# Inverting the delta rule's 128x128 triangles as two 64x64 halves and one corner

**Profile.** The page is one execution under the profiler, slowest core; times in us unless marked ns, Lnnn a source line. Parts: engine busy times, 40 slices in busy tenths (PEclk is TensorE's granted clock), DMA queues, the critical chain, the costliest instruction groups (busy, mean ns, idle before and its releaser), DMA issues. The chain is left out here.

```text
span 6261.5 us, 59049 instructions
## 1 busy us (share of the span) xinstructions
PE 5298.1 (85%) x22113; PEld 2981.8 (48%) x22113; DVE 1952.7 (31%) x3355; ACT 1365.2 (22%) x2114; POOL 737.8 (12%) x499
## 2 busy tenths in 40 slices
PE   6688898896989568799989768879788876999899
PEld 2264664742544344344434326577575642444344
DVE  5344343402620541211100144444432642111101
ACT  2122122101420540222200113223222420222200
POOL 0030230200010000000000013234220001000000
PEclk9898898898999779899999889889899998999999
DMA  3401000011011112111123111100110000111111
GB/s 78 77 6 32 25 8 27 18 44 26 1 52 41 35 47 62 34 40 37 37 84 102 57 39 34 39 26 14 39 31 7 1 14 28 38 39 37 39 37 49
DMA packets 301477, 231.89 MB, mean 37 GB/s; under 512 B 30211, under 2 KB 266550, under 8 KB 301238
## 3 DMA queue, kind: packets, MB, share of 16 engines
q1 hardware_dynamic: 301274, 228.95, 13.1%
HBM read 204.25 MB, written 24.67 MB: 37 GB/s over the span
## 5 line engine op out<-in xcount | busy, mean ns | idle before, releaser
L628 PE MATMUL psum<-ffn_in,up_slots 128*128 128x512 f32 x2816 | 1213.9, 594 | 65.9 <-DMA up_slots<-in_w_up_dram 41.6
L628 PEld LDWEIGHTS psum<-ffn_in,up_slots 128*128 128x128 f32 x2816 | 536.7, 191 | 743.0 <-issue 743.0
L665 DVE SCALAR_TENSOR_TENSOR conv<-u,conv_cols_a,conv 128x1024 f32<-128x1024 f32 x88 | 113.0, 1285 | 984.8 <-ACT conv L647 984.8
L442 PE MATMUL psum<-hidden,w_slots 128*128 128x512 f32 x704 | 305.1, 596 | 17.1 <-DMA w_slots<-in_w_down_dram 17.1
L2136 PE MATMUL psum<-hidden,w_slots 128*128 128x512 f32 x704 | 306.1, 596 | 10.7 <-DMA w_slots<-in_ffn_w_down_dram 10.7
L644 ACT ACTIVATE u<-psum 128x512 f32<-128x512 f32 x176 | 105.3, 598 | 894.0 <-PE psum L628 894.0
L2660 PE MATMUL psum<-h,w_slots 128*128 128x512 f32 (+1 forms) x576 | 224.4, 549 | 46.0 <-issue 43.8
L679 POOL TENSOR_TENSOR hidden<-conv 128x1024 f32 x44 | 103.1, 2342 | 1324.9 <-DVE conv L669 1324.9
L442 PEld LDWEIGHTS psum<-hidden,w_slots 128*128 128x128 f32 x704 | 134.7, 191 | 187.5 <-issue 169.6
L2136 PEld LDWEIGHTS psum<-hidden,w_slots 128*128 128x128 f32 x704 | 133.9, 191 | 177.5 <-issue 166.5
L1556 PE MATMUL psum<-x,w_slots 128*128 128x512 f32 x384 | 174.2, 617 | 35.0 <-issue 24.7
(11 more groups left out here) (543 smaller groups left out, 8505.4 us busy)
## 6 DMA issues: line engine op xcount, KB each, us to landing
mod_slots<-in_w_mod_dram SPq DMA_DIRECT2D x12, 2048.0 KB, 9.5
up_slots<-in_ffn_w_up_dram SPq DMA_DIRECT2D x44, 512.0 KB, 3.8
up_slots<-in_w_up_dram SPq DMA_DIRECT2D x44, 512.0 KB, 3.9
w_slots<-in_w_in_dram SPq DMA_DIRECT2D x38, 512.0 KB, 4.8
w_slots<-in_ffn_w_down_dram SPq DMA_DIRECT2D x8, 1408.0 KB, 12.6
w_slots<-in_w_down_dram SPq DMA_DIRECT2D x8, 1408.0 KB, 7.0
rows_in<-in_x_dram SPq DMA_DIRECT2D x16, 512.0 KB, 3.7
gate_w<-in_w_in_dram SPq DMA_DIRECT2D x16, 512.0 KB, 5.9
```

The lines of the kernel that those rows point to most:

```text
L442: last = nc.tensor.matmul(T.ps[2 * s + j][:, :], slots[:, s, k, :], rhs(k)[:, j * HALF:(j + 1) * HALF], start=(k == 0), stop=(k == kt - 1))
L628: last = nc.tensor.matmul(T.ps[b][:, :], slots[:, q, k, :], h[:, k, j * HALF:(j + 1) * HALF], start=(k == 0), stop=(k == KD - 1))
L665: nc.vector.scalar_tensor_tensor(out=conv[:, q, :], in0=u[:, q, first:first + S], scalar=conv_w[first][:, bass.ds(col, 1)], in1=conv[:, q, :],
```

**Timings so far.**

| what | value |
|---|---|
| median of 3 runs | 6264.05 us (6260.63 to 6269.35) |
| the profiled execution, its span | 6263.3 us, 6261.5 us |
| TensorE matmul, share of the span | 85% |
| VectorE, ScalarE, GpSimd, shares | 31%, 22%, 12% |
| inversion of one head, window 3852.80 to 3936.00 us: PE, DVE, ACT, POOL busy | 80.34, 37.22, 18.95, 38.74 of 83.20 us |
| granted TensorE clock in that window | 0.96 |
| L1905, ScalarE copy of a product, 128x512 (timeline) | 0.60 us |
| L1914, L1915, VectorE subtraction, 128x512 and 128x256 | 0.69, 0.42 us |
| L1861, GpSimd mask, 128x512 and 128x256 | 1.27, 0.73 us |
| idle time of VectorE before L2800 in the stage that prepares | 7.35 us |

**Task.**

```python
lower = jnp.einsum("bhnid,bhnjd->bhnij", k_beta, k) * decay_strict
eye = jnp.eye(C, dtype=jnp.float32)
t_inv = lax.linalg.triangular_solve(lower + eye, jnp.broadcast_to(eye, lower.shape),
                                    left_side=True, lower=True, unit_diagonal=True)
u = t_inv @ (v * beta[..., None])
w = t_inv @ (k_beta * jnp.exp(g_cum)[..., None])
```

**Change tried.**

`invert_halves` replaces `invert_blocks` for these heads. The two 64x64 triangles on a tile's diagonal are packed as 64 columns: the upper triangle on partitions 0 to 63, the lower on 64 to 127. Five levels join blocks up to 64, each product done as two of 64x64x64, one on the lower and one on the upper partitions. The corner, which ties the two halves, is then worked out by two products, for the transpose alone, and the whole inverse is put together in a tile of its own. The groups are of 5 tiles. The stage that prepares packs the halves with the decay multiplied in, and turns the first inverse by halves.

```diff
+def invert_halves(nc, T, lt, inv, inv_t, xs, lm, groups, levels, level_mask, join=None):
+    levels = list(levels)
+    nl, ng = len(levels), len(groups)
+    keep_inv = nl if join else nl - 1
+    LO, HI = slice(0, CH), slice(CH, P)
+    def bank(b, cnt):
+        return T.ps[b][:, 0:cnt * CH].rearrange("p (q n) -> p q n", q=cnt)
+    with stage(nc, "joined", "x_made", "x_kept", "y_made", "yt_made", "inv_made", "inv_t_made", "corner_x", "corner_kept", "corner_y",
+               "diag_kept", "cleared", "corner_done") as (
+            block, joined, x_made, x_kept, y_made, yt_made, inv_made, inv_t_made, corner_x, corner_kept, corner_y, diag_kept, cleared,
+            corner_done):
+        @block.gpsimd
+        def _(pool):
+            for i, k in enumerate(levels):
+                for g, (u0, cnt, d) in enumerate(groups):
+                    if i >= 1:
+                        pool.wait_ge(x_made, (i - 1) * ng + g + 1)
+                    nc.gpsimd.tensor_tensor(lm[:, u0:u0 + cnt, :], lt[:, u0:u0 + cnt, :], level_mask(k, d).to_broadcast([P, cnt, CH]),
+                                            ALU.mult).then_inc(joined, 1)
+        @block.tensor
+        def _(pe):
+            def halves(out, at, lhs, rhs, u):
+                for half in (LO, HI):
+                    last = nc.tensor.matmul(T.ps[out][half, at * CH:(at + 1) * CH], lhs[half, u, :], rhs[half, u, :], start=True, stop=True)
+                return last
+            for i in range(nl):
+                for g in range(ng + 1):
+                    if g < ng:
+                        st, (u0, cnt, _) = i * ng + g, groups[g]
+                        pe.wait_ge(joined, st + 1)
+                        if st >= 2:
+                            pe.wait_ge(x_kept, st - 1)
+                        if i >= 1:
+                            pe.wait_ge(inv_made, st - ng + 1)
+                        for q in range(cnt):
+                            last = halves(st % 2, q, lm, inv, u0 + q)
+                        last.then_inc(x_made, 1)
+                    if g >= 1:
+                        st, (u0, cnt, _) = i * ng + g - 1, groups[g - 1]
+                        pe.wait_ge(x_kept, st + 1)
+                        if st >= 2:
+                            pe.wait_ge(inv_t_made, st - 1)
+                        if i >= 1:
+                            pe.wait_ge(inv_t_made, st - ng + 1)
+                        if i < keep_inv:
+                            if st >= 2:
+                                pe.wait_ge(inv_made, st - 1)
+                            for q in range(cnt):
+                                last = halves(2 + st % 2, q, inv_t, xs, u0 + q)
+                            last.then_inc(y_made, 1)
+                        for q in range(cnt):
+                            last = halves(4 + st % 2, q, xs, inv_t, u0 + q)
+                        last.then_inc(yt_made, 1)
+            if join:
+                lt_full = join[0]
+                n = ng // 2
+                for i in range(n):
+                    u0, cnt, _ = groups[i]
+                    pe.wait_ge(inv_made, (nl - 1) * ng + n + i + 1)
+                    for q in range(cnt):
+                        nc.tensor.matmul(T.ps[6 + i][HI, q * CH:(q + 1) * CH], lt_full[LO, u0 + q, HI], inv[LO, u0 + q, :], start=True,
+                                         stop=True)
+                        last = nc.tensor.matmul(T.ps[6 + i][LO, q * CH:(q + 1) * CH], lt_full[HI, NTC + u0 + q, LO],
+                                                inv[HI, NTC + u0 + q, :], start=True, stop=True)
+                    last.then_inc(corner_x, 1)
+                for i in range(n):
+                    u0, cnt, _ = groups[i]
+                    pe.wait_ge(corner_kept, i + 1)
+                    pe.wait_ge(inv_t_made, (nl - 1) * ng + n + i + 1)
+                    for q in range(cnt):
+                        nc.tensor.matmul(T.ps[i][LO, q * CH:(q + 1) * CH], xs[HI, u0 + q, :], inv_t[HI, u0 + q, :], start=True, stop=True)
+                        last = nc.tensor.matmul(T.ps[i][HI, q * CH:(q + 1) * CH], xs[LO, u0 + q, :], inv_t[LO, NTC + u0 + q, :],
+                                                start=True, stop=True)
+                    last.then_inc(corner_y, 1)
+        @block.scalar
+        def _(act):
+            for st in range(nl * ng):
+                u0, cnt, _ = groups[st % ng]
+                act.wait_ge(x_made, st + 1)
+                if st >= ng:
+                    act.wait_ge(yt_made, st - ng + 1)
+                nc.scalar.activation(xs[:, u0:u0 + cnt, :], bank(st % 2, cnt), ACT.Copy).then_inc(x_kept, 1)
+            if join:
+                full = join[1]
+                act.wait_ge(yt_made, nl * ng)
+                for i in range(ng // 2):
+                    u0, cnt, _ = groups[i]
+                    act.wait_ge(corner_x, i + 1)
+                    nc.scalar.activation(xs[:, u0:u0 + cnt, :], bank(6 + i, cnt), ACT.Copy).then_inc(corner_kept, 1)
+                for g, (u0, cnt, d) in enumerate(groups):
+                    act.wait_ge(inv_t_made, (nl - 1) * ng + g + 1)
+                    nc.scalar.activation(full[LO, u0:u0 + cnt, LO], inv_t[LO, u0:u0 + cnt, :], ACT.Copy).then_inc(diag_kept, 1)
+                for i in range(ng // 2):
+                    u0, cnt, _ = groups[i]
+                    act.wait_ge(corner_y, i + 1)
+                    nc.scalar.activation(full[LO, u0:u0 + cnt, HI], T.ps[i][LO, 0:cnt * CH].rearrange("p (q n) -> p q n", q=cnt), ACT.Copy,
+                                         scale=-1.0).then_inc(corner_done, 1)
+        @block.vector
+        def _(dve):
+            if join:
+                nc.vector.memset(join[1][HI, 0:NTC, LO], 0.0).then_inc(cleared, 1)
+                nc.vector.memset(join[1][LO, NTC:GUNITS, HI], 0.0).then_inc(cleared, 1)
+            for st in range(nl * ng):
+                u0, cnt, _ = groups[st % ng]
+                us = slice(u0, u0 + cnt)
+                dve.wait_ge(yt_made, st + 1)
+                if st < keep_inv * ng:
+                    nc.vector.tensor_tensor(inv[:, us, :], inv[:, us, :], bank(2 + st % 2, cnt), ALU.subtract).then_inc(inv_made, 1)
+                nc.vector.tensor_tensor(inv_t[:, us, :], inv_t[:, us, :], bank(4 + st % 2, cnt), ALU.subtract).then_inc(inv_t_made, 1)
+            if join:
+                full = join[1]
+                for g, (u0, cnt, d) in enumerate(groups):
+                    dve.wait_ge(inv_t_made, (nl - 1) * ng + g + 1)
+                    nc.vector.tensor_copy(full[HI, u0:u0 + cnt, HI], inv_t[HI, u0:u0 + cnt, :]).then_inc(diag_kept, 1)
+                for i in range(ng // 2):
+                    u0, cnt, _ = groups[i]
+                    dve.wait_ge(corner_y, i + 1)
+                    nc.vector.tensor_scalar(full[HI, NTC + u0:NTC + u0 + cnt, LO],
+                                            T.ps[i][HI, 0:cnt * CH].rearrange("p (q n) -> p q n", q=cnt), -1.0, None, ALU.mult
+                                            ).then_inc(corner_done, 1)
...
-GGROUPS = [(d * NTC + g, min(4, NTC - g), d) for d in range(DIRS) for g in range(0, NTC, 4)]
+GGROUPS = [(d * NTC + g, 5, d) for d in range(DIRS) for g in (0, 5)]
...
-                inv_t = solve.enter_context(sbuf(nc, "gdn_inv_t", [P, GUNITS, P]))
+                whole = solve.enter_context(sbuf(nc, "gdn_inverse", [P, GUNITS, P]))
                 with ExitStack() as tmp:
-                    inv = tmp.enter_context(sbuf(nc, "gdn_inv", [P, GUNITS, P]))
-                    gdn_prepare(nc, T, A, n, slots, eps, cols, q_dec, end_decay, lt, intra, k_tm, v, inv, inv_t, h)
-                    xs = tmp.enter_context(sbuf(nc, "gdn_x", [P, GUNITS, P]))
-                    lm = tmp.enter_context(sbuf(nc, "gdn_lm", [P, GUNITS, P]))
-                    invert_blocks(nc, T, lt, inv, inv_t, xs, lm, GGROUPS, range(1, 7),
-                                  lambda k, d: T.join_mask7[:, d * 7 + k:d * 7 + k + 1, :])
-                gdn_scan(nc, T, n, cols, q_dec, end_decay, lt, intra, k_tm, v, inv_t, o_sum)
+                    lt_half = tmp.enter_context(sbuf(nc, "lt_halves", [P, GUNITS, CH]))
+                    inv = tmp.enter_context(sbuf(nc, "gdn_inv", [P, GUNITS, CH]))
+                    inv_t = tmp.enter_context(sbuf(nc, "gdn_inv_t", [P, GUNITS, CH]))
+                    gdn_prepare(nc, T, A, n, slots, eps, cols, q_dec, end_decay, lt, intra, k_tm, v, inv, inv_t, lt_half, h)
+                    xs = tmp.enter_context(sbuf(nc, "gdn_x", [P, GUNITS, CH]))
+                    lm = tmp.enter_context(sbuf(nc, "gdn_lm", [P, GUNITS, CH]))
+                    invert_halves(nc, T, lt_half, inv, inv_t, xs, lm, GGROUPS, range(1, 6),
+                                  lambda k, d: T.half_joins[:, d * 6 + k:d * 6 + k + 1, :], (lt[:, :, 0, :], whole))
+                gdn_scan(nc, T, n, cols, q_dec, end_decay, lt, intra, k_tm, v, whole, o_sum)
...
```

(35 more changed lines are left out.)

**Forecast.** TensorE was taken to bound the inversion, run for four heads: about 71.5 us against 81, 9.5 us a head, 38 us in all, giving 6225 us, 8 times in 10 between 6125 and 6256 us.

**Effect.** New time over old: 0.974, so faster.

The changed kernel takes 6101.74 us (median of 4 runs, 6095.53 to 6106.34), the kernel before 6263.76 us in the same series: a ratio of 0.974, 95% interval 0.9723 to 0.9757, 162 us less. The profiled execution's span is 6100.4 us against 6261.5 us.

What follows compares the result with a forecast made beforehand.

Steps and rivals of the forecast that it cites:

- the price of a 64-column instruction: In the inversion's levels: 54 ns each, from sixteen instructions of one RWKV scan chunk (474.61 to 475.47 us); levels cost 65 us.
- Starts in the scan lie in pairs: In the RWKV scan: a hint that the two halves run at the same time, left open and not counted on.
- The side case: In the inversion's levels: a mean of 36 ns an instruction would put the time near 6140 us; no chance given.
- the forecast's own sum: Per head's inversion: levels 65 us, chain 5 to 6 us, start 1 us, about 71.5 us against 81.
- TensorE does set the pace: In the inversion of the triangles: TensorE is the bound, busy 80.34 of the 83.20 us of one stretch.
- The counts: In one head's inversion: 5 levels x 3 products x 20 tiles x 2 halves x 2 instructions are 1200; corner adds 80.
- The chain behind the last level: At the inversion's end: new update, corner product, copy, four diagonal copies and two ScalarE evictions, with hand-overs 5 to 6 us.
- VectorE's extra pieces: In the stage before the inversion: the added VectorE work falls where that engine idles, 7.35 us.

**Why the prediction was right in direction and wrong in size.**

The forecast was 6225 us (6125 to 6256). Measured were 6101.74 us: faster, as forecast, but by 162 us in place of 38.

**The main cause of the gain: the two halves of a tile run in the array at the same time.** In the changed kernel TensorE does a level's 240 instructions in 7.17 us, 29.9 ns each, at a granted clock of 1.00. With as many instructions all put into one quarter of the array, 64 rows by 64 columns (the lower half twice, the upper left out), one product of a group of five tiles, 20 instructions, took 2.13 us at a clock of 0.50; with the second of each pair sent to the other half of the result's partitions, and nothing else changed, it took 1.06 us at that same clock. At the full clock an instruction without a partner costs 58 ns, read in the middle of a run of 20 in one quarter: 1.17 us for 20, against 0.58 us in the changed kernel. A head has 60 such products (five levels, four groups, three each), so the overlap is worth about 60 x (1.17 - 0.58) = 35 us a head, some 140 of the 162 us (an estimate). The Trainium skill, "TensorEngine Tiling (Array Packing)", section "Key Properties", says that different tiles can execute weight loads and matmuls in parallel; these runs agree, for tiles that differ in rows alone (0.58 us a product at 1.00), in columns alone (1.06 us at 0.50) and in both (0.58 us at 1.00).

**The step that failed: the price of a 64-column instruction was read from the RWKV scan, 54 ns, and carried to the inversion as the price of one instruction, without a look at the clock and with the overlap put at nothing. There it measured 29.9 ns.** That stretch of the scan, 471 to 476 us, ran at a granted clock of 0.50. At that clock one quarter alone needs 107 ns, and pairs in two quarters 53 ns each. So the scan's 54 ns already held the overlap that the forecast left out, at half the clock of the stage that it was carried to. The overlap halves the price and the half clock doubles it, so the number came out near the 58 ns that an instruction alone costs at the full clock, and looked like one without overlap. In the inversion the overlap stayed and the half clock did not.

The trace before held the other price too. The first chunk of the same scan has the same sixteen instructions at a granted clock of 1.00 (first and last rows of the sixteen, then the window):

```profile
466.14 0.33 PE L1970 MATMUL psum<-z,token_major 64*64 64x64 f32 x4 [0.28 <-DVE z L1933]
...
466.59 0.28 PE L1978 MATMUL psum<-lt_rb,z 64*64 64x64 f32 x3
```

```profile
466.10:466.70 0.60, 0.56 (x16) 0.56 (x16) 0.18 (x1) 0.00 (x0) 0.00 (x0) 1.00 0.00 0
```

The last of them starts at 466.65 us, so by the forecast's own reckoning they cost 32 ns each there, not 54.

**"Starts in the scan lie in pairs, but the mean stays at 54 ns, so I don't count on it."** The starts were the evidence, and the mean was no evidence against them, since it was never set beside the clock of its own stretch. The side case, a mean of 36 ns and a time near 6140 us, was nearest the truth. With 29.9 ns in place of 54 the forecast's own sum gives 1200 x 24 ns = 29 us a head less, 6225 - 116 = 6109 us, 7 us from the measured time. That it comes so near is partly luck: by that sum the inversion takes 42.6 us a head where it measured 44.6, and the 13 us that the stage before it gave are not in the sum at all.

**What held.** TensorE does set the pace: with the same products in another order (the five lower ones of a group, then the five upper), which changes nothing for the other engines, the kernel took 54 us longer. The counts, 1200 instructions for the levels and 80 for the corner, are those of the trace. Without overlap the change would have been worth little: 6102 + 140 is near 6240 us (an estimate, at the full clock), some 20 us under the time before. The chain behind the last level was forecast at 5 to 6 us; from the end of the last level's products at 3885.5 us to the end of the last eviction at 3889.5 us it takes 4 us.

**What was missed beside it: 13 us in the stage that prepares.** The forecast had VectorE's extra pieces fall where it idles, which they did (its idle time there went from 7.35 to 3.50 us in the first head), and looked no further. But GpSimd's 12 operations on up to 512 columns became 8 on 320, and end at 3832.6 us, before VectorE's convolution of v; in the kernel before they ran until 3844.4 us, beside it. The same convolution on VectorE before (timeline, first head):

```profile
3836.88 1.75 DVE L2761 TENSOR_SCALAR gdn_v<-raw,taps 128x1024 f32<-128x1024 f32 x1
3838.68 2.18 DVE L2763 SCALAR_TENSOR_TENSOR gdn_v<-raw,taps,gdn_v 128x1024 f32<-128x1024 f32 x1
3840.89 2.17 DVE L2766 SCALAR_TENSOR_TENSOR gdn_v<-raw,taps,gdn_v 128x1024 f32<-128x1024 f32 x1
...
3843.82 0.90 DVE L2763 SCALAR_TENSOR_TENSOR gdn_v<-raw,taps,gdn_v 128x256 f32<-128x256 f32 x1
3844.76 0.48 DVE L2766 SCALAR_TENSOR_TENSOR gdn_v<-raw,taps,gdn_v 128x256 f32<-128x256 f32 x1
```

and after:

```profile
3833.84 0.74 DVE L2897 TENSOR_SCALAR gdn_v<-raw,taps 128x1024 f32<-128x1024 f32 x1
3834.62 1.28 DVE L2899 SCALAR_TENSOR_TENSOR gdn_v<-raw,taps,gdn_v 128x1024 f32<-128x1024 f32 x1
3835.94 1.28 DVE L2902 SCALAR_TENSOR_TENSOR gdn_v<-raw,taps,gdn_v 128x1024 f32<-128x1024 f32 x1
```

6.10 us became 3.30 us for the same work in the three operations on 1024 columns, on a chain that ends the stage. The trace before shows the same within itself: the operation on 256 columns took 0.90 us while GpSimd still worked, and 0.48 us just after GpSimd had ended; in the changed kernel both such operations took 0.48 us. No run put GpSimd's work back by itself, so that this is the reason is read from the two traces alone; the 2.8 us are most of the 3.8 us that the stage gave in the first head. Why the stages behind the inversion became about 1 us a head longer is open.

**The clock is the second condition.** With both products of a pair on the lower rows, overlap was there but the granted clock stayed at 0.50, and the kernel took 6203.42 us, 102 us more than the changed one. In the inversion the changed kernel's clock is 1.00 within about 7 us of the stage's start, as the old one's was within 8; that is a part of the gain that the forecast took for granted without looking.

**What to carry to other kernels.**

Read the granted clock of the very stretch from which a price is taken, and carry the price over by the clock; where starts of instructions lie in pairs, ask whether it is a price with a partner or without. Products of 64x64x64 such as these are worth splitting off where their neighbours in program order lie in other rows or other columns of the array. Alternate them matmul by matmul (two instructions each here), since runs of ten instructions in one quarter already gave back a third of the gain (54 of 162 us). Look afterwards at the clock, for it was the difference between 6102 and 6203 us.

**What the hardware showed that was not expected.**

- Leaving half of a stage's matmuls out made the kernel slower, 6205.26 us against 6101.74: with products on the lower rows alone the granted clock stayed at 0.50 for the whole inversion, from 3846 to 3909 us of the first head.
- The clock stayed at 0.50 through the first head's inversion as well where the lower products came in runs of 20 (6304.44 us, 0.7% above the kernel before), with TensorE busy all the time. In the other heads it rose to 1.00 only after some 60 us of the same work, in the third head at about 4394 us. What decides that isn't shown here.
- Matmuls started out of program order: with the five lower products first, the next product's first instruction started at 3856.47 us, and instructions of the product in front at 3856.53 and 3856.59 us. The Trainium skill, "TensorE: Matmul & The Clock Gate", section "Part 3: Packing small matmuls — row/col tiling", has matmuls in strict program order at start and end; the starts in this trace differ, and the measurement decides (the ends are modelled in these profiles and show nothing). The overlap reaches only some way ahead: each change of quarter saved 0.37 us at a clock of 0.50, for runs of 10 and of 20 alike.
